# A decoder step on eight cores: opening matmuls dropped, a constant block loaded first, short sums done by VectorE, and some work reordered

### What is the reference?

```python
def _layer(x, c, ...):
    mod = (jax.nn.silu(c) @ w_ada + b_ada)[:, None, :]
    sh1, sc1, gt1, sh2, sc2, gt2 = jnp.split(mod, 6, axis=-1)
    h = _rmsnorm(x, g1n) * (1 + sc1) + sh1
    mix, new_conv, C1, n1, m1 = _mixer(h, ...)      # w_in, gated conv and mLSTM, w_out
    x = x + gt1 * mix
    h = _rmsnorm(x, g2n) * (1 + sc2) + sh2
    x = x + gt2 * (jnp.square(jax.nn.relu(h @ w_up)) @ w_down)
    return x, new_conv, C1, n1, m1
# in _mixer, a chunk of 128 rows: the log forget gates are summed up over the rows
    b = jnp.cumsum(fc, axis=-1)
    w_log = bL[..., None] - b + ic
    C_new = decay[..., None, None] * C + jnp.einsum('bhs,bhsd,bhsv->bhdv', ws, kc, vc)
# D_MODEL 1024, prompt 1024 rows, 8 samples of 4 rows, 4 heads, D_FF 4096; the outputs are
# the rows y after a last rmsnorm, and the states (conv, C, n, m) of prompt and samples
```

### Which lines change?

The eighteen products of ones by ones (`warm`) go. The first part of PACK becomes a tensor of its own and is the first load of the SyncE queue, not the second of ScalarE's. VectorE builds, with three shifted adds, the sum over all later blocks of the log gates (LFC), and one matmul takes the place of seven. VectorE adds the squares of pairs 0, 1 and 2, so that each of the two sums of squares takes four matmuls, not eight. ScalarE takes one of the eight scaled slices of HFX. Two `dada` halves leave the G stage and stand between the merges, and `sstate` comes after the last merge.

```diff
@@ schedule()
-    ev = [("warm", 10), ("ada", 0), ("turned", 0), ("warm", 8), ("xt", 0), ("wk", 0), ("xt", 1), ...
+    ev = [("ada", 0), ("turned", 0), ("xt", 0), ("wk", 0), ("xt", 1), ...
-        ev += [("G", d), between[d]] + some((0, 2, 2, 1, 2, 2, 1, 2)[d]) + ...
+        ev += [("G", d), between[d]] + some((0, 1, 2, 1, 2, 1, 2, 1)[d]) + ...
-    ... ("lin", "GA", 3), ("semb", 0), ("premerge", 0), ("lin", "GB", 0), ("merge", 0),
-           ("lin", "GB", 1), ("merge", 1), ("lin", "GB", 2), ("merge", 2), ("sstate", 0), ("lin", "GB", 3), ("merge", 3), ("merge", 4)]
+    ... ("lin", "GA", 3), ("semb", 0)] + some(1) + [("premerge", 0), ("lin", "GB", 0), ("merge", 0),
+           ("lin", "GB", 1), ("merge", 1)] + some(1) + [("lin", "GB", 2), ("merge", 2), ("lin", "GB", 3), ("merge", 3), ("sstate", 0), ("merge", 4)]
@@ SyncE
+            sp.dma_start(PACK[:, 0:PACK1], pack1_d).then_inc(S("pack_in"), 16)
             for t in range(2):
                 sp.dma_start(RAW[:, 0, t], ada0_d[t]).then_inc(S("ada0_in") if t == 0 else raw_in[0], 16)
@@ ScalarE
             act.dma_start(CC[:], c_d).then_inc(S("c_in"), 16)
-            act.dma_start(PACK[:, 0:PACK1], pack_d[:, 0:PACK1]).then_inc(S("pack_in"), 16)
@@ TensorE, decay
-                for back in range(1, 8):
-                    mm(SM[:, D_AT + H * back:D_AT + 32], ONES, LF[:, 0:8 - back, :]..., start=False, stop=back == 7)
+                mm(SM[:, D_AT + H:D_AT + 32], ONES, LFC[:]..., start=False, stop=True)
@@ TensorE, sums
-                for k in range(KT):
-                    if _ and k >= 6:
+                for k in (0, 1, 6, 7):
+                    if k == 0:
+                        pe.wait_ge(S("sq2_sum"), 4 if _ else 2)
+                    elif _ and k >= 6:
                         pe.wait_ge(S("sq2_last"), k - 5)
-                    elif k % 2 == 0:
-                        pe.wait_ge(S("sq2_done"), (k // 2 + 1) + (4 if _ else 0))
+                    elif k == 6:
+                        pe.wait_ge(S("sq2_done"), 4)
@@ ScalarE, rms2
+                act.wait_ge(*evicted("OUT", 3))
+                act.wait_ge(S("mod_rows_done"), 3)
+                f(HFX[:, 7, 0:L], X2[:, 7, 0:L], ACT.Copy, scale=A2[:, 7, 0:1]).then_inc(S("hx_last"), 1)
@@ VectorE, logf
-                tt(LF[:], LF[:], NVALID..., ALU.mult).then_inc(S("lf_done"), 1)
+                own.link(tt(LF, LF, NVALID..., ALU.mult))
+                own.link(tt(LF2[:, 4:11], LFZ[:, 4:11], LFZ[:, 3:10], ALU.add))
+                own.link(tt(LF4[:, 4:11], LF2[:, 4:11], LF2[:, 2:9], ALU.add))
+                tt(LFC[:], LF4[:, 4:11], LF4[:, 0:7], ALU.add).then_inc(S("lf_done"), 1)
@@ VectorE, squares
+            def sq_add(pair, n):
+                dve.wait_ge(S("sq2_done"), 4 * (n // 2) + pair + 1)
+                if n:
+                    dve.wait_ge(S("sq2_sum"), n)
+                tt(SQ2[:, 0:2], SQ2[:, 0:2], SQ2[:, 2 * pair:2 * pair + 2], ALU.add).then_inc(S("sq2_sum"), 1)
@@ VectorE, lin
+                    if kind == "OUT" and i >= 2:
+                        sq_add(i - 1, i - 2)
                     if (kind, i) == ("DOWN", 15):
+                        sq_add(1, 2)
+                        sq_add(2, 3)
-                        for k in (2 * i, 2 * i + 1):
+                        for k in (2 * i, 2 * i + 1) if i < 3 else (6,):
                             ins = ts(HFX[:, k, 0:L], X2[:, k, 0:L], A2[:, k, 0:1], None, ALU.mult)
```

More of the change, by code:

```diff
@@ L68, in schedule @@
 def schedule():
-    ev = [("warm", 10), ("ada", 0), ("turned", 0), ("warm", 8), ("xt", 0), ("wk", 0), ("xt", 1), ("kmm", 0, 0), ("ada0b", 0), ("kmm", 0, 1),
+    ev = [("ada", 0), ("turned", 0), ("xt", 0), ("wk", 0), ("xt", 1), ("kmm", 0, 0), ("ada0b", 0), ("kmm", 0, 1),
           ("turned0b", 0), ("wk", 1), ("kmm", 0, 2), ("ada", 1), ("kmm", 1, 0), ("xt", 2), ("turned", 1), ("wk", 2), ("kmm", 1, 1), ("kmm", 1, 2),
@@ L92, in schedule @@
     for d in range(KT):
-        ev += [("G", d), between[d]] + some((0, 2, 2, 1, 2, 2, 1, 2)[d]) + small.get(d, []) + ([("silu", 0)] if d == 0 else [])
+        ev += [("G", d), between[d]] + some((0, 1, 2, 1, 2, 1, 2, 1)[d]) + small.get(d, []) + ([("silu", 0)] if d == 0 else [])
     ev += [("scoremm", 0), ("lin", "BG", 2)] + some(1) + [("scores", 0), ("lin", "BG", 3), ("conv", 0)] + some(1)
@@ L97, in schedule @@
     ev += [("lin", "O", 0), ("turn", 0), ("lin", "O", 1), ("sturn", 0)] + some(2) + [("lin", "O", 2), ("num", 0)] + some(2) + [("lin", "O", 3), ("lin", "GA", 0),
-           ("hturn", 0), ("lin", "GA", 1)] + some(2) + [("lin", "GA", 2), ("state", 0), ("lin", "GA", 3), ("semb", 0), ("premerge", 0), ("lin", "GB", 0), ("merge", 0),
-           ("lin", "GB", 1), ("merge", 1), ("lin", "GB", 2), ("merge", 2), ("sstate", 0), ("lin", "GB", 3), ("merge", 3), ("merge", 4)]
+           ("hturn", 0), ("lin", "GA", 1)] + some(2) + [("lin", "GA", 2), ("state", 0), ("lin", "GA", 3), ("semb", 0)] + some(1) + [("premerge", 0), ("lin", "GB", 0), ("merge", 0),
+           ("lin", "GB", 1), ("merge", 1)] + some(1) + [("lin", "GB", 2), ("merge", 2), ("lin", "GB", 3), ("merge", 3), ("sstate", 0), ("merge", 4)]
     ev += [("lin", "OUT", i) for i in range(4)] + [("rms2", 0), ("lin", "UP", 0), ("h2", 0)]
@@ L186, in build @@
     c_rows_d = din("c_rows", [P, 2, D])
-    pack_d = din("pack", [P, PACKN])
+    pack1_d, pack_d = din("pack1", [P, PACK1]), din("pack", [P, PACKN - PACK1])
     C0_d = din("C0", [P, H, DV])
@@ L254, in build @@
     GP = sb("GP", [P, 8, 2 * H])
-    LF = sb("LF", [P, 8, H])
+    LFZ = sb("LFZ", [P, 12, H])
+    LF = LFZ[:, 4:12, :]
+    LF2 = sb("LF2", [P, 11, H])
+    LF4 = sb("LF4", [P, 11, H])
+    LFC = sb("LFC", [P, NPRI, H])
     IG = sb("IG", [P, 8, H])
@@ L480, in _ @@
                     sp.dma_start(XO[:, :, 0:NH], x_own_d).then_inc(S("x_in"), 16)
-                    sp.dma_start(PACK[:, PACK1:PACKN], pack_d[:, PACK1:PACKN]).then_inc(S("pack2_in"), 16)
+                    sp.dma_start(PACK[:, PACK1:PACKN], pack_d).then_inc(S("pack2_in"), 16)
             for half in range(2):
@@ L491, in _ @@
             pool.memset(ONESR[:].bitcast(F32), 1.0).then_inc(S("consts_set"), 1)
+            pool.memset(LFZ[:], 0.0)
+            pool.memset(LF2[:], 0.0)
+            pool.memset(LF4[:], 0.0)
             pool.memset(WGA[:], 0.0).then_inc(S("consts_set"), 1)
@@ L704, in decay @@
                 mm(SM[:, D_AT:D_AT + 28], STRI, LF[:, 0:7, :].rearrange("p t h -> p (t h)"), start=False, stop=False)
-                for back in range(1, 8):
-                    mm(SM[:, D_AT + H * back:D_AT + 32], ONES, LF[:, 0:8 - back, :].rearrange("p t h -> p (t h)"), start=False, stop=back == 7)
+                mm(SM[:, D_AT + H:D_AT + 32], ONES, LFC[:].rearrange("p t h -> p (t h)"), start=False, stop=True)
                 mm(SM[:, B7_AT:B7_AT + H], TRI, LF[:, 7, :], start=True, stop=True)
@@ L879, in lin @@
                             pe.wait_ge(S("hx_done"), k // 2 + 1)
+                        if t == 0 and (kind, i, k) == ("UP", 0, 7):
+                            pe.wait_ge(S("hx_last"), 1)
                         if t == 0 and (kind, i) == ("UP", LATE):
@@ L983, in gates @@
                 own.link(f(GP[:], GP[:], ACT.Tanh, scale=1.0 / CAP))
-                own.link(f(LF[:], GP[:, :, H:2 * H], ACT.Exp, scale=-CAP))
-                f(LF[:], LF[:], ACT.Ln, bias=1.0).then_inc(S("sp_done"), 1)
+                own.link(f(LF, GP[:, :, H:2 * H], ACT.Exp, scale=-CAP))
+                f(LF, LF, ACT.Ln, bias=1.0).then_inc(S("sp_done"), 1)
             def wl(_):
@@ L1307, in logf @@
                 dve.wait_ge(S("sp_done"), 1)
-                tt(LF[:], LF[:], NVALID.rearrange("p (t h) -> p t h", h=H), ALU.mult).then_inc(S("lf_done"), 1)
+                own.link(tt(LF, LF, NVALID.rearrange("p (t h) -> p t h", h=H), ALU.mult))
+                own.link(tt(LF2[:, 4:11], LFZ[:, 4:11], LFZ[:, 3:10], ALU.add))
+                own.link(tt(LF4[:, 4:11], LF2[:, 4:11], LF2[:, 2:9], ALU.add))
+                tt(LFC[:], LF4[:, 4:11], LF4[:, 0:7], ALU.add).then_inc(S("lf_done"), 1)
                 own.link(stt(IG[:], GP[:, :, 0:H], CAP, NEGM.rearrange("p (t h) -> p t h", h=H), ALU.mult, ALU.add))
@@ L1627 @@
             c_rows=np.repeat(np.stack([arr(c_prompt)[0], arr(c_sample)[c]])[None], P, axis=0),
-            pack=arr(np.concatenate([ident, params, tris, -valid, (1 - valid) * NEGBIG, np.full((P, 1), float(before > 0)), arr(arr(state_n)[0, c].T), w_gate,
+            pack1=arr(np.concatenate([ident, params], axis=1)),
+            pack=arr(np.concatenate([tris, -valid, (1 - valid) * NEGBIG, np.full((P, 1), float(before > 0)), arr(arr(state_n)[0, c].T), w_gate,
                                      tiles(arr(state_conv)[0, c]).reshape(P, -1), padded(arr(arr(state_m)[0, c][:, None])),
```

### What does the profiler show before the change?

One profiled execution on the slowest core, in us unless ns is written; L12 is line 12 of the kernel. 1 busy time (PEld: TensorE's weight loads), 2 busy tenths in 40 slices (PEclk: granted clock), 3 DMA queues, 4 the chain that ended last, 5 costly groups with the idle time before them and its releaser, 6 DMA issues.

```text
span 406.6 us, 7971 instructions; the slowest of 8 cores (401.3 to 406.6 us)
## 1 busy us (share of the span) xinstructions
PE 392.2 (96%) x3022; PEld 360.5 (89%) x3022; DVE 205.1 (50%) x487; ACT 111.5 (27%) x263; POOL 35.3 (9%) x45
## 2 busy tenths in 40 slices
PE   4999999999999999999999999999999999999994
PEld 4877766899888998999999899989999999999994
DVE  0345516495479989759915573433615763000003
ACT  2234407484933430021113334112200110000001
POOL 0000000000000000009960003110000000000000
PEclk9799999989999999999999999999999999999998
DMA  6999999999345546695989669999999999999701
GB/s 181 314 327 314 343 320 323 334 330 328 143 152 209 207 173 241 215 303 186 337 280 331 218 197 297 333 222 258 300 351 296 335 329 348 338 340 339 278 0 53
DMA packets 18230, 109.01 MB, mean 268 GB/s; under 512 B 2176, under 2 KB 3344, under 8 KB 6672
## 3 DMA queue, kind: packets, MB, share of 16 engines
q1 hardware_dynamic: 17168, 106.24, 78.9%
q0 software_dynamic: 736, 2.13, 1.6%
q10 hardware_dynamic: 288, 0.13, 0.2%
HBM read 106.89 MB, written 1.61 MB: 267 GB/s over the span
## 4 chain that ended last, share of the span: by engine, by line
PE 88%; DVE 7%; DMA 2%; issue 1%; DVEq 0%; ACT 0%; ACTq 0%
PE PS L884 58%; PE PS L649 4%; DVE JUNK L1225 4%; PE PS L761 3%; PE PS L652 3%; PE PS L655 3%; PE PS L725 2%; DMA PACK<-pack 2%; PE PS L726 2%; PE PS L727 2%; PE PS L623 2%; PE PS L585 2%; DVE XPL L1337 1%; PE PS L834 1%; PE PS L669 1%
## 5 line engine op out<-in xcount | busy, mean ns | idle before, releaser
L884 PEld LDWEIGHTS PS<-HF,RAW 128*128 128x128 f32 x1376 | 159.2, 190 | 3.5 <-issue 2.6
L884 PE MATMUL PS<-HF,RAW 128*128 128x132 f32 (+1 forms) x1376 | 160.5, 277 | 0.7 <-ACT TMP L1143 0.7
L1225 DVE SCALAR_TENSOR_TENSOR JUNK<-RAW,SILU 128x1024 f32<-128x1024 f32 x64 | 84.4, 1319 | 4.7 <-DVE JUNK L1225 0.5
L884 PE MATMUL PS<-U,RAW 128*128 128x132 f32 x512 | 57.8, 276 | 0.0
L884 PEld LDWEIGHTS PS<-U,RAW 128*128 128x128 f32 x512 | 57.7, 190 | 0.0
L1486 DVE SCALAR_TENSOR_TENSOR X<-PS,MOD,X 128x128 f32<-128x128 f32 (+1 forms) x32 | 7.0, 278 | 62.6 <-PE PS L884 62.6
L1010 ACT ACTIVATE XPH<-XP,RSX 128x128 fp32r<-128x128 f32 x56 | 17.2, 390 | 25.3 <-PE PS L727 25.2
L649 PE MATMUL PS<-WKH,XTH 128*128 128x512 f32 x56 | 24.1, 430 | 0.0
L725 PE MATMUL PS<-KHI,XPH 128*128 128x512 f32 x56 | 22.5, 401 | 1.2 <-DVE XPL L1337 1.2
L652 PE MATMUL PS<-WKH,XTL 128*128 128x512 f32 x56 | 22.2, 397 | 0.0
L655 PE MATMUL PS<-WKL,XTH 128*128 128x512 f32 x56 | 22.2, 396 | 0.0
(11 more groups left out here) (298 smaller groups left out, 433.0 us busy)
## 6 DMA issues: line engine op xcount, KB each, us to landing
RAW<-w_ada_rows SPq DMA_DIRECT2D x16, 1024.0 KB, 11.0
RAW<-w_up SPq DMA_DIRECT2D x16, 1024.0 KB, 13.9
RAW<-w_down SPq DMA_DIRECT2D x16, 1024.0 KB, 17.5
RAW<-w_ada SPq DMA_DIRECT2D x7, 1024.0 KB, 19.0
RAW<-w_xc SPq DMA_DIRECT2D x4, 1024.0 KB, 20.1
RAW<-w_cg SPq DMA_DIRECT2D x4, 1024.0 KB, 10.1
RAW<-w_bg SPq DMA_DIRECT2D x4, 1024.0 KB, 5.5
RAW<-w_v SPq DMA_DIRECT2D x4, 1024.0 KB, 7.7
```

The lines of the kernel that those rows point to most:

```text
L884: ins = mm(out[:, t], weights(kind, i, t, k), x(k), start=first and k == 0, stop=last and k == KT - 1)
L1225: ins = stt(JUNK[:], raw_rows(slot)[:, t], 0.5, SILU[:, q], ALU.mult, ALU.mult, accum_out=MOD[:, m, q:q + 1])
```

### How fast was the old version?

| what | value |
|---|---|
| time, median of the runs | 408.78 us (408.52 to 428.46) |
| time of the profiled execution | 409.25 us |
| its span, slowest core (core 2) | 406.6 us |
| spans of cores 0 to 7 | 401.8, 403.5, 406.6, 401.4, 404.0, 401.3, 405.2, 403.0 us |
| their mean granted TensorE clocks | 0.994, 0.994, 0.985, 0.998, 0.987, 0.998, 0.986, 0.995 |
| TensorE (PE) busy on core 2 | 392.2 us, 96% |
| VectorE (DVE), ScalarE (ACT) busy | 205.1 us, 50%; 111.5 us, 27% |
| share of the chain that ended last | PE 88%, DVE 7%, DMA 2% |
| the fourteen matmul passes of L706 (decay) | from 77.89 us, 1.71 us together |
| LF ready for them, by VectorE L1309 | starts 77.00 us, 0.19 us |
| granted clock on core 2, 10 to 15 us | 0.50 |
| granted clock on core 3, 8 to 16 us | 1.00 |
| sums of squares at the very end, L834 | from 399.00 us, 1.96 us together |

### What happened to the run time?

The edit cost 6.5% of the run time.

The changed kernel took 434.17 us as the median of six timings (431.62 to 439.15), the kernel before 408.64 us beside it: a ratio of 1.0646, 95% interval 1.0603 to 1.0688. It is slower by 6.5%, where I had forecast 405.5 us and at most 409.5.

The account below looks back on a forecast made before the run. TensorE was taken to bound the kernel, busy for 392.2 of 406.6 us. Gains of 5.0 us including the start, less 1.7 us for the new stall, left 3.3 us: 405.5 us, range 401.5 to 409.5.

Parts of the forecast that it names:

- the half clock at the start: Opening: TensorE idles until the keys, which then open at half clock; two microseconds earlier, two more at half speed.
- the strongest slow case: Stores land as late as on core 2, over 4 us of stall, and the cold start costs 2 us more: 410.5 us.
- The stall ahead of UP 3: Before UP 3: state stores issued about 3.9 us later make TensorE wait 0 to 4 us, counted as 1.7.
- the wait for the last merge: At the last merge: TensorE's wait of 1.0 us closes because the state products fill it.
- The decay products: Decay sums: fewer products take 1.3 us less of 1.71, less 0.6 us waiting for three adds, gain 0.7.
- the sums ahead of UP: Sums of squares before UP: four of eight go, half of 1.96 us, gain 0.9.
- The start: Opening: PACK first and no products of ones, 0.5 us gained; a loss near 2 us on cores whose PACK came early.
- The keys: Opening: first key products start near 11.4 us instead of 13.6 us.
- those for XPL: G stage: TensorE's waits for XPL, 1.2 us, close.
- the last square: End of the kernel: fewer sums gain 0.4 us, since the last square sets the pace there.

### Why was the prediction wrong?

The forecast was 405.5 us, range 401.5 to 409.5; the measured median was 434.17 us, ratio 1.0646.

**The main cause: a granted clock of 0.81 for 160 us, worth about 23 to 25 us.** In one and the same execution of the changed kernel, core 0 was granted 0.81 from 83 to 243 us and took 429.5 us with TensorE busy for 409.05 us; core 3, at 1.00 in that time, took 406.9 us with TensorE busy for 384.32 us. Both run the same program. No wait explains the difference: from 84 to 240 us TensorE was busy all but 0.05 us on both. The prediction took its sum from the 408.78 us of the kernel before and named the half clock at the start as the only clock that could matter. The failed step is that unspoken one, that every core keeps its clock behind the start as in the profile of before. The times before had a sign of it: one of them was 428.46 us. The range had a fault of its own: the strongest slow case that the prediction names, 410.5 us, lies above its upper end of 409.5.

**What the change has to do with it is shown only in part.** The changed kernel had the stretch in 6 of 6 timings where the kernel before had a like time in 1 of 6, and in a later series in 8 of 11 where the kernel before had it in 14 of 33. In a series on another chip the kernel before had it in 13 of 13. So it is no property of the change alone. The change seems to make it more frequent, but the share moved as much from series to series, each on its own chip. In the profiles of the first measurement and of the series with 13 of 13 it begins at 83 to 90 us; what sets it off is not shown. One idea, that it comes only because the eighteen products of ones are gone, is refuted: the changed kernel with the products put back had the stretch on all eight cores and took 452.44 us, and leaving out the products alone gave a ratio of 0.9986 to a kernel before that had the stretch as well. That their absence makes it more frequent is not excluded. The new start alone (6 of 11), one decay product in place of seven alone (3 of 11) and the late scaling of the states alone (4 of 10) are not told apart from the kernel before (14 of 33). Which part raises the chance is not settled.

**A second stretch.** Where the first one came anyway, all changes but the missing products of ones took 452.44 us against 430.19 us: behind the stall ahead of the fourth UP step (UP 3), where TensorE waits for the late state stores, some 6 us at half clock and some 5 us at full clock, all eight cores fell to 0.81 again, for the 115 us that were left. That the stall brings it is an inference from the order of events, and two things speak against the stall as the only cause. With the states scaled early, and so without that stall, two of six timings were at 433 us, but four still at 444 to 446. And kernels whose states are scaled early had single timings as long: the kernel before 454.96 and 476.68 us, with a new start alone 456.04 us, without the products of ones 475.53 us.

**Without the stretch the sum was wrong too: about 2 us slower, not 3.3 us faster.** The ratio is 1.0048 (1.0023 to 1.0073). Up to the sums of squares ahead of UP the gains came: from the first gate product, at about 62 us, the changed kernel took 213.3 to 213.4 us on every core of its 408.33 us execution, the kernel before 216.6 to 216.7 us and on two cores 218.3. Behind it they were lost: from the first to the last sum of squares the changed kernel took 119.9 to 123.8 us, the kernel before 117.0 to 118.0. By terms:

- The stall ahead of UP 3, where TensorE waits for VectorE's tile TL and TL for the state stores, was named, as the argument against, and sized at 0 to 4 us, counted as 1.7. It was 4.5 to 6.7 us on the eight cores of the first execution and 2.8 to 5.1 us in the one of 408.33 us. The stores, issued behind the last merge, took 18.6 to 22.5 us to land, while TensorE came earlier; I took the landing times of most other cores before (16 to 20 us) for the likely ones.
- Behind the stall the clock was granted at 0.51 for some 7 us (290 to 297 us on core 4 of the 408.33 us execution). TensorE worked for more than 4 us of that, at half speed, so some 2 us were lost. The prediction gave a price for half clock at the start and none here. The late states alone, in the kernel before, cost 3.5 us (ratio 1.0087), with the wait for the last merge already saved. In the changed kernel with the states early, two cores at full clock took 117.2 and 119.9 us from the first to the last sum of squares, where with them late it was 119.9 to 123.8 us, in different series.
- The decay products were counted as 0.7 us and gave 2.0 (ratio 0.9952). The adds cost a wait of 0.5 us where 0.6 was counted, and on cores that kept their clock 0.4 us was left at the sums ahead of UP. The rest came from the clock: with the seven short products it had fallen to half for 3.4 us on some cores, 0.57 on core 2 from 80 to 84 us. That row was in the trace before and I did not connect it.
- The start was counted as 0.5 us, and products of ones gone and constants first together gave a ratio of 0.9978 (0.9961 to 0.9995), 0.9 us. The traces show no such gain: the first gate product stands at 61.7 to 64.4 us before and at 61.4 to 65.1 us with the new start alone. The keys did start near the forecast 11.4 us (10.94 us on core 3 of the changed kernel), and then ran at half speed up to about 16.7 us there, as the prediction had feared. The size forecast lies within the error of the runs, but the traces do not bear it out.
- The other waits moved as forecast: those for XPL (1.2 us) and the last merge (1.0 us) are gone, the sums ahead of UP take 1.06 us in place of 1.96. At the end TensorE now waits 0.5 us for the last square.

The Trainium skill (TensorE: Matmul & The Clock Gate, section "Seeing it yourself") describes a peak-current limiter that takes "the whole die" to 13/16 of the clock once three of its cores run dense matmuls, and holds it while the load lasts. The level agrees with the rows (0.81), and with the products of ones put back all eight cores did fall. The rest does not agree as stated: in the first execution of the changed kernel pairs of cores fell, 0 and 1 and 4 and 5, while 2, 3, 6 and 7 stayed at 1.00; all had then run matmuls without a gap of note for some 70 us; and core 0 came back to 1.00 at 243 us with TensorE still fully busy. By that rule the forecast should have held a case of this kind, with the price that the 428.46 us among the times of before showed.

### What carries over to other kernels?

Before summing microseconds of waits, look at the spread of the times before: one time 5% above the rest, in a kernel that keeps all cores busy, can be the sign of a lower granted clock. Give that its own chance in the forecast, look at the granted clock of every core before a time is laid to the change, and compare timings that stand on the same side. When a store or a load is issued later, carry its full time to landing, that of the core where it took longest, to the first engine that waits for it. A TensorE stall of some 5 us cost here the stall and the work at half clock behind it, some 2 us more.

### What did the runs show of the hardware that I had not expected?

- The stretch at 0.81 came in pairs of cores with the same start and end within a pair, give or take 1 us. It began between 83 and 90 us, and in the profiles of the first measurement and of the chip where the kernel before always had it, it lasted 159 to 162 us on every core that had it. In profiles on the chip where no kernel kept its clock, it came in pieces of about 15 us on cores 0 to 3, and in shorter and longer ones on cores 4 to 7.
- The same kernel had it seldom, in part or always in different series: 408.64 (1 of 6 at 428), 407.46 (14 of 33 above 427), 430.19 and 446.59 us for the kernel before.
- A run of short products, 1.71 us in all, with some narrow ones around it went with a fall of the granted clock to half: 10 of 40 cores with it, 0 of 48 with one product in place of the seven. The chain of waits doesn't show this, since TensorE counts as busy.
- In the opening without the products of ones the granted clock reads 1.00 on every core of the changed kernel, but the matmuls run at half speed. On core 3 a key product of 512 columns takes 0.63 us, as it did at a granted 0.50 in the kernel before, and from 17 us on 0.40. So there the duration tells the clock, not the clock row:

```profile
10.00:15.00 5.00, 4.06 (x23) 2.45 (x24) 2.77 (x3) 1.67 (x2) 0.00 (x0) 1.00 0.99 325
12.82 0.63 PE L660 MATMUL PS<-WKH,XTL 128*128 128x512 f32 x1
17.50 0.40 PE L660 MATMUL PS<-WKH,XTL 128*128 128x512 f32 x1
```
